# Cross attention's output projection: from eight feature tiles to a sum over heads in four PSUM banks

## What was changed

The projection is summed head by head. For head h one chunk of `w_xo` (128 rows x 1024 columns) is multiplied with that head's output, for all eight output tiles at once, into the four `big` banks (two tiles each): the function `wide`, which the feed-forward layers use already. It runs in the same loop as the heads' chains, one head per turn from turn 4 on. Scores move to the accumulator bank of the head's own query tile, the transposes to `mis` bank 0, and all head outputs to `mis` bank 1. Query tile i waits for the exponential of head i - 2. Chunk splits stand in all eight turns of the loop on ScalarE and VectorE. The residual is added bank by bank at the end (`add_wide`), with the split for the next norm and the sum of squares.

```diff
         def XO(h):
-            return (big[:, 3, 0:T], mis[:, 1, 0:T])[h % 2]
+            return mis[:, 1, 0:T]
+        def XS(h):
+            return acc[:, (TILE["xq"] + h) % 2, :]
...
# TensorE
             def xa_scores(h):
                 pe.wait_ge(acc_free, TILE["xq"] + h + 1)
-                if h >= 2:
-                    pe.wait_ge(sem("xa_p"), h - 1)
                 for tt in range(TT):
-                    ins = pe.matmul(big[:, h % 2, tt * T:tt * T + T], QT[:, h, tt * P:tt * P + P], MK[:, h, :],
+                    ins = pe.matmul(XS(h)[:, tt * T:tt * T + T], QT[:, h, tt * P:tt * P + P], MK[:, h, :],
...
             def xa_out(h):
                 pe.wait_ge(sem("xa_pt"), h + 1)
-                if h >= 2:
-                    pe.wait_ge(yl_ready, Y_BASE["xa"] + h - 1)
+                if h >= 1:
+                    pe.wait_ge(yl_ready, Y_BASE["xa"] + h)
...
+            def wide(c, slot, uh, ul, first, last):
+                chunk_ready(c)
+                for m in range(KD):
+                    o = big[:, m // 2, (m % 2) * T:(m % 2) * T + T]
+                    ins = three(o, slot, m * P, uh, ul, first and m % 2 == 0, last)
+                    if last and m in (1, 3, 5):
+                        ins.then_inc(sem("bank_done"), 1)
+                ins.then_inc(w_used, 1)
+
-            for i in range(XA_HEADS + 3):
+            for i in range(2 * XA_HEADS):
                 if i < XA_HEADS:
+                    if i >= 2:
+                        pe.wait_ge(sem("xa_p"), i - 1)
                     tile(START["xq"] + i, TILE["xq"] + i, XH, XL, ...)
...
-                if i >= 3:
+                if 3 <= i <= XA_HEADS + 2:
                     xa_out(i - 3)
-            for i in range(4):
-                c = START["xo"] + i
-                chunk_ready(c)
-                for m in range(2):
-                    t = TILE["xo"] + 2 * i + m
-                    acc_ready(t)
-                    for k in range(4):
-                        if i == 0 and m == 0:
-                            pe.wait_ge(yl_ready, Y_BASE["xa"] + k + 1)
-                        ins = three(acc[:, t % 2, 0:T], c % SPL, (4 * m + k) * P, YH[:, k], YL[:, k], k == 0, k == 3)
-                    ins.then_inc(sem("xo_half") if m == 0 else w_used, 1)
+                if i >= XA_HEADS:
+                    h = i - XA_HEADS
+                    pe.wait_ge(yl_ready, Y_BASE["xa"] + h + 1)
+                    wide(START["xo"] + h, (START["xo"] + h) % SPL, YH[:, h], YL[:, h], h == 0, h == XA_HEADS - 1)
...
# ScalarE
-            for i in range(XA_HEADS + 3):
-                if i < XA_HEADS:
-                    sp.to(START["xq"] + i + 1 + AHEAD)
+            for i in range(2 * XA_HEADS):
+                sp.to(START["xq"] + i + 1 + AHEAD)
...
-            for i in range(4):
-                sp.to(START["xo"] + i + 1 + AHEAD)
-                prep_one("ff", 2 * i)
-                prep_one("ff", 2 * i + 1)
+            prep("ff")
...
# VectorE
+            def add_wide(c, layer, ready, count=1, norm=None, summed=False):
+                def x_lows(k0):
+                    for k in (k0, k0 + 1):
+                        x_low(norm, k)
+                    if summed:
+                        for k in (k0, k0 + 1):
+                            add_square(norm, k)
+                for b in range(4):
+                    if b < 3:
+                        dve.wait_ge(sem("bank_done"), 3 * layer + b + 1)
+                    else:
+                        used(c)
+                    x = X[:, 2 * b:2 * b + 2, :].rearrange("p k t -> p (k t)")
+                    dve.tensor_tensor(x, big[:, b, :], x, ALU.add).then_inc(ready, count)
+                    if norm is not None and b > 0:
+                        x_lows(2 * b - 2)
+                if norm is not None:
+                    x_lows(KD - 2)
+
-            for i in range(XA_HEADS + 3):
+            for i in range(2 * XA_HEADS):
...
+                sp.to(START["xq"] + i + 1 + AHEAD)
                 if i < XA_HEADS:
-                    sp.to(START["xq"] + i + 1 + AHEAD)
                     used(START["xq"] + i)
...
-            for i in range(4):
-                dve.wait_ge(sem("xo_half"), i + 1)
-                residual(TILE["xo"] + 2 * i, 2 * i, "ff")
-                sp.to(START["xo"] + i + 1 + AHEAD)
-                used(START["xo"] + i)
-                residual(TILE["xo"] + 2 * i + 1, 2 * i + 1, "ff")
-                after_residual(2 * i, "ff")
-                after_residual(2 * i + 1, "ff")
+            add_wide(START["xo"] + XA_HEADS - 1, 0, x_ready, 2, norm="ff", summed=True)
...
# host: the order of the weights in the stream
-              _outer(a["w_xo"][0], 8).reshape(4, 2, P, 512).transpose(0, 2, 1, 3).reshape(4, P, CH),
+              _rows(a["w_xo"][0]),
```

More of the change, by code:

```diff
@@ L219, in program @@
         for name, count in [("xbc", 6), ("q", 4), ("k", 4), ("z", 4), ("v", 2), ("mem_k", 4), ("mem_v", 2),
-                            ("w_out", 8), ("xq", 4), ("xo", 8), ("ff", FF_TILES), ("pw1", 16), ("pw2", 8),
+                            ("w_out", 8), ("xq", 4), ("ff", FF_TILES), ("pw1", 16), ("pw2", 8),
                             ("ffn0", 2 * UP_TILES), ("nsa_kc", 2), ("nsa_vc", 2), ("nsa_ks", 2), ("nsa_kw", 2),
@@ L1099, in xa_turn @@
                     for tt in range(TT):
-                        ins = pe.transpose(big[:, 2, m * T + tt * P:m * T + tt * P + P],
+                        ins = pe.transpose(mis[:, 0, m * T + tt * P:m * T + tt * P + P],
                                            SEG_P(h)[:, tt, m * P:m * P + P], con("ident"))
@@ L1153, in _ @@
             pe.wait_ge(u_low, 1)
-            wide(C0 + 2, (C0 + 2) % SPL, 0, True, False)
+            wide(C0 + 2, (C0 + 2) % SPL, UH[:, 0], UL[:, 0], True, False)
             S = 6
@@ L1161, in _ @@
                     pe.wait_ge(u_low, t * 6 + j)
-                    wide(t * 12 + (C0 + 2 * j), (C0 + 2 * j) % SPL, (j - 1) % 2, False, False)
+                    wide(t * 12 + (C0 + 2 * j), (C0 + 2 * j) % SPL, UH[:, (j - 1) % 2], UL[:, (j - 1) % 2], False, False)
             for j in range(26, FF_TILES):
@@ L1165, in _ @@
                 pe.wait_ge(u_low, j)
-                wide(C0 + 2 * j, (C0 + 2 * j) % SPL, (j - 1) % 2, False, False)
+                wide(C0 + 2 * j, (C0 + 2 * j) % SPL, UH[:, (j - 1) % 2], UL[:, (j - 1) % 2], False, False)
             pe.wait_ge(u_low, FF_TILES)
-            wide(C0 + 2 * FF_TILES - 1, (C0 + 2 * FF_TILES - 1) % SPL, (FF_TILES - 1) % 2, False, True)
+            wide(C0 + 2 * FF_TILES - 1, (C0 + 2 * FF_TILES - 1) % SPL, UH[:, (FF_TILES - 1) % 2], UL[:, (FF_TILES - 1) % 2], False, True)
             sum_squares("final")
@@ L1227, in step @@
                     pe.wait_ge(u_low, uc)
-                    wide(c + 2, (cs + 2) % SPL, us % 2, first, False)
+                    wide(c + 2, (cs + 2) % SPL, UH[:, us % 2], UL[:, us % 2], first, False)
                 for t, js in turns_of_up(pe):
@@ L1234, in ffn @@
                 c = C0 + 3 * UP_TILES - 1
-                wide(c, c % SPL, (UP_TILES - 1) % 2, False, True)
+                wide(c, c % SPL, UH[:, (UP_TILES - 1) % 2], UL[:, (UP_TILES - 1) % 2], False, True)
             ffn(0)
@@ L1364, in xa_exp @@
                 for tt in range(TT):
-                    ch.add(act.activation(SEG_P(h)[:, tt, :], big[:, h % 2, tt * T:tt * T + T], ACT.Exp,
+                    ch.add(act.activation(SEG_P(h)[:, tt, :], XS(h)[:, tt * T:tt * T + T], ACT.Exp,
                                           bias=XSTAT[:, 0, h % 2, tt:tt + 1], accum_out=XSTAT[:, 1, h % 2, tt:tt + 1]))
@@ L1377, in _ @@
                     act.wait_ge(sem("xa_t"), h + 1)
-                    act.activation(XPT(h).rearrange("p m t -> p (m t)"), big[:, 2, :],
+                    act.activation(XPT(h).rearrange("p m t -> p (m t)"), mis[:, 0, :],
                                    ACT.Copy).then_inc(sem("xa_pt"), 1)
-                if i >= 3:
+                if 3 <= i <= XA_HEADS + 2:
                     h = i - 3
@@ L1757, in _ @@
                     dve.wait_ge(sem("xa_s"), h + 1)
-                    dve.tensor_reduce(XSTAT[:, 0, h % 2, :], big[:, h % 2, :].rearrange("p (a m) -> p a m", a=2), AX,
+                    dve.tensor_reduce(XSTAT[:, 0, h % 2, :], XS(h).rearrange("p (a m) -> p a m", a=2), AX,
                                       ALU.max, negate=True).then_inc(sem("xa_nm"), 1)
-                if i >= 3:
+                if 3 <= i <= XA_HEADS + 2:
                     h = i - 3
@@ L1805, in _ @@
             sp.to(START["pw1"] + AHEAD)
[L1807 to L1823, removed]
+            add_wide(C0 + 2 * FF_TILES - 1, 1, sem("x_res"))
             rstd_done("final")
@@ L1954, in ffn @@
                 if i == 0:
-                    add_wide(C0 + 3 * UP_TILES - 1, 1, x_ready, 2, norm="mix2_1")
+                    add_wide(C0 + 3 * UP_TILES - 1, 2, x_ready, 2, norm="mix2_1")
                 else:
```

(2 more changed lines are left out.)

## The program it belongs to

```python
def memory_cross_attention(hn, mem, g_mem, w_q, w_k, w_v, w_o):
    ...
    logits = jnp.einsum("bshd,bmhd->bhsm", q, k) * (1.0 / math.sqrt(XA_HEAD_DIM))
    p = jax.nn.softmax(logits, axis=-1)
    o = jnp.einsum("bhsm,bmhd->bshd", p, v).reshape(b, s, XA_DIM).astype(hn.dtype)
    return o @ w_o.astype(hn.dtype)      # 4 heads of 128 features, w_o is 512 x 1024

h = h + memory_cross_attention(rmsnorm(h, norm_xa_g[l]), mem, ...)
h = h + sqrelu_mlp(rmsnorm(h, norm_ff_g[l]), w_ff1[l], w_ff2[l])
```

## The kernel as it stood

| what | value |
|---|---|
| median of 3 runs | 1143.38 us (1142.57 to 1145.54) |
| profiled execution: time, span | 1141.42 us, 1139.6 us |
| TensorE matmul busy | 1076.3 us (94%) |
| VectorE busy | 788.4 us (69%) |
| ScalarE busy | 534.6 us (47%) |
| mean granted TensorE clock | 0.988 |
| chain that ended last | TensorE 77%, VectorE 13%, ScalarE 5% |

### Profiler output for the unedited kernel

One profiled execution on the slowest core, in us unless ns is written; L12 is line 12 of the kernel. 1 busy time (PEld: TensorE's weight loads), 2 busy tenths in 40 slices (PEclk: granted clock), 3 DMA queues, 4 the chain that ended last, 5 costly groups with the idle time before them and its releaser, 6 DMA issues.

```text
span 1139.6 us, 22909 instructions
## 1 busy us (share of the span) xinstructions
PE 1076.3 (94%) x8721; PEld 1023.1 (90%) x8721; DVE 788.4 (69%) x1314; ACT 534.6 (47%) x917; POOL 122.7 (11%) x140
## 2 busy tenths in 40 slices
PE   5999889799999989997999999997989999999998
PEld 4999679699999989877999999996878999999998
DVE  4876667655567767685776776759866667777676
ACT  5453555544443453217644444455435545444442
POOL 0060020011123300002001001040110000100100
PEclk9999999899999999999999999999999999999999
DMA  8563205255554634221565555663530025655551
GB/s 316 153 195 99 94 21 184 76 177 183 183 175 158 205 117 149 75 76 57 165 204 184 175 192 186 179 166 117 186 111 1 2 75 172 198 176 192 181 184 61
DMA packets 46438, 165.25 MB, mean 145 GB/s; under 512 B 5153, under 2 KB 6177, under 8 KB 46241
## 3 DMA queue, kind: packets, MB, share of 16 engines
q1 hardware_dynamic: 45216, 163.24, 45.1%
q10 hardware_dynamic: 1152, 1.05, 0.4%
HBM read 162.17 MB, written 1.05 MB: 143 GB/s over the span
## 4 chain that ended last, share of the span: by engine, by line
PE 77%; DVE 13%; ACT 5%; issue 3%; POOL 1%; DMA 1%; DVEq 0%; SPq 0%; ACTq 0%
PE acc L876 15%; PE acc L878 14%; PE acc L877 14%; PE big L876 6%; PE big L878 6%; PE big L877 6%; DVE WL L1504 4%; PE mis L884 2%; DVE CD L1871 2%; PE acc L480 2%; ACT WH L1254 2%; PE big L451 1%; PE acc L937 1%; PE acc L938 1%; PE acc L939 1%
## 5 line engine op out<-in xcount | busy, mean ns | idle before, releaser
L1504 DVE TENSOR_TENSOR WL<-WR,WH 128x1024 fp32r<-128x1024 f32 x302 | 378.8, 1269 | 148.4 <-ACT WH L1254 139.2
L876 PE MATMUL acc<-XH,WH 128*128 128x256 f32 x1392 | 404.8, 291 | 20.7 <-DVE WL L1504 13.2
L878 PE MATMUL acc<-XH,WL 128*128 128x256 f32 x1392 | 395.4, 284 | 0.0
L877 PE MATMUL acc<-XL,WH 128*128 128x256 f32 x1392 | 395.1, 284 | 0.0
L1254 ACT ACTIVATE WH<-WR 128x1024 fp32r<-128x1024 f32 x302 | 312.2, 1051 | 126.0 <-PE acc L878 82.7
L876 PEld LDWEIGHTS acc<-XH,WH 128*128 128x128 f32 x1392 | 268.2, 193 | 25.3 <-issue 17.8
L877 PEld LDWEIGHTS acc<-XL,WH 128*128 128x128 f32 x1392 | 267.8, 192 | 1.3
L878 PEld LDWEIGHTS acc<-XH,WL 128*128 128x128 f32 x1392 | 267.8, 192 | 0.0
L876 PE MATMUL big<-UH,WH 128*128 128x256 f32 x608 | 170.9, 281 | 0.9 <-POOL UL L1990 0.8
L877 PE MATMUL big<-UL,WH 128*128 128x256 f32 x608 | 169.6, 279 | 0.0
L878 PE MATMUL big<-UH,WL 128*128 128x256 f32 x608 | 169.6, 279 | 0.0
(11 more groups left out here) (296 smaller groups left out, 1294.7 us busy)
## 6 DMA issues: line engine op xcount, KB each, us to landing
WR<-weights SPq DMA_DIRECT2D x302, 512.0 KB, 3.6
X<-x_t SPq DMA_DIRECT2D x4, 256.0 KB, 6.2
MEM<-mem_t SPq DMA_DIRECT2D x1, 1024.0 KB, 9.7
result_t<-X SPq DMA_DIRECT2D x4, 256.0 KB, 2.2
CON<-constants SPq DMA_DIRECT2D x1, 896.0 KB, 11.8
CBUF<-KCV ACTq DMA_DIRECT2D x4, 128.0 KB, 5.4
CBUF<-KCV ACTq DMA_DIRECT2D x4, 127.5 KB, 6.5
SML<-small_weights SPq DMA_DIRECT2D x1, 480.0 KB, 14.2
```

Of the source, the lines that this page charges most:

```text
L876: pe.matmul(out, wh, hi, start=start, stop=False, skip_group_check=True)
L877: pe.matmul(out, wh, lo, start=False, stop=False, skip_group_check=True)
L878: return pe.matmul(out, wl, hi, start=False, stop=stop, skip_group_check=True)
L1504: dve.tensor_tensor(WL[:, cs % SPL], WR[:, cs % RAW], WH[:, cs % SPL].bitcast(F32), ALU.subtract).then_inc(w_low, 1)
```

## A guess before measuring

TensorE was taken to bound the kernel around the change, except in the attention's softmax chain. Overlap -6, tile waits +3, splits +1 and tail +6 gave +4 us on 1143.4, so 1147.5 us, range 1142 to 1152 us.

## Timing with the edit

Change in run time: +0.26%.

The changed kernel takes 1145.63 us (median of 16 runs, 1143.90 to 1150.17) beside 1143.24 us for the kernel before (16 runs): a ratio of 1.0026, with a 95% interval of 1.0018 to 1.0035. That is about 3 us slower (2 to 4). The profiled execution has a span of 1143.6 us.

The account below looks back on a forecast made before the run.

Parts of the forecast that it names:

- slower by over 0.3%: Whole kernel: the outcome given chance 0.56, beside 0.29 for within 0.3% and 0.15 for faster by over 0.3%.
- The tail: After the last projection chunk: residual adds, lows and squares in a row on VectorE, about 8 us, 2 hidden: +6 us.
- The overlap: Attention's softmax chain: two of four projection chunks fill TensorE's idle and slow-clock time, some 6 of 7.1 us back.
- the tile waits: Query tiles 2 and 3 wait for exponentials of heads 0 and 1; about 3 us reach the softmax chain.
- weight splits between the heads: Weight splits stand between the softmax steps of heads 2 and 3: another 1 us.
- the clock in the heads' part: Softmax chain: the first projection chunk starts at the low clock, so not all 7.1 us come back.
- The other side: Projection work keeps the clock high, tile waits vanish, 7 us return against 3: 1139 us; faster by over 0.3%, chance 0.15.
- nothing is made up: Feed-forward stage behind the change: full of TensorE work, so it makes up none of the loss.

## Looking back

### Why the prediction was right

The forecast was 1147.5 us, slower by 4 us, from a sum of -6 + 3 + 1 + 6. The kernel came out at 1145.63 us, slower by 3 us (2 to 4), inside the range of 1142 to 1152 us and in the direction foretold. The chance given most weight, slower by over 0.3%, was narrowly missed: the ratio is 1.0026. The tail, the largest cost, was right in size and cause; that the other terms added up to about the right sum was partly luck.

The numbers below are read from one stretch of the traces, from the sum-of-squares matmul of the norm in front of query tile 1 to the first sum of the feed-forward layer. It took 45.93 us before and 49.11 us after.

**The main cause is the serial tail.** When the projection is summed head by head, no bank is finished before the last chunk, and the residual adds, the lows for the next norm and the sum of squares stand in one row on VectorE behind it. From the projection's end to the norm's sum of squares the changed kernel takes 8.65 us where the kernel before took 3.23. With the new projection and the old order of the heads, so no overlap at all, the same part took 8.64 us. Moving one chunk split from ahead of that row to behind it shortened the part by 1.68 us, and handing the seven adds of squares to TensorE shortened it by 1.31 us. TensorE's clock is not the cause: with the scores moved back out of the accumulator it stayed at 1.00 through the tail, and the part still took 8.47 us, with VectorE's row at 8.95 us as in the changed kernel.

**The tail's size: right, by a slightly different sum.** The forecast took about 8 us of work, 2 us of it hidden, so +6. Measured was a row of 8.95 us on VectorE with 0.54 us of it hidden, +5.4 us to the norm's sum and +0.5 us behind it. Less was hidden because a chunk split stood ahead of the first add, which began at 223.27 us, 0.54 us before the projection ended; without that split in front the first add began 1.5 us earlier, counted from the stretch's start. The forecast had named the splits only inside the heads' part. It also took the adds at 3.4 us, their time before; as four of 128x512 in place of eight of 128x256 they took 2.7 us (4 x 0.683).

**The overlap and the tile waits: the net right by luck, the terms not.** The forecast had -6 us for the projection work put into the idle heads' part, +3 us for query tiles 2 and 3, which wait for exponentials because the scores lie in their accumulator bank, and +1 us for weight splits between the heads: a net of -2. The projection's end came 2.71 us earlier. But 1.41 us of this is no overlap: the kernel with the new projection behind the old order of the heads gained it too, since its projection no longer waits for splits between its chunks, and the forecast had no such term. Against that kernel the overlap gave 1.30 us as it stands and 2.98 us with the scores moved back out of the accumulator, so without the tile waits. The term of -6 us was thus the most mis-sized: some 3 us were shown, with whatever the splits cost still in them. The tile waits cost 1.7 us at the projection's end, and 2.2 us of the whole stretch, although tile 3 began 3.8 us late. The share of the splits (+1 us in the forecast) was not tried by itself.

**The step that failed in its mechanism is the clock in the heads' part.** The forecast had the first projection chunk start at the low clock. In the changed kernel the granted clock stayed at 1.00 there and the chunk took 3.22 us. With the tile waits the idle pieces were 1.92 us or less; without them one piece of 2.77 us was back, the clock behind it averaged 0.71 and the chunk took 4.58 us. So a part of what the waits cost came back as clock, and removing them gave less than their delay. The low clock turned up in the tail, where it had not been expected: 0.60 on average from 225.0 to 233.1 us. It cost there about 0.5 us: with the scores moved back out of the accumulator, where the clock stayed at 1.00, the time up to the norm's sum was 0.18 us shorter and from there to the first feed-forward sum 0.36 us shorter.

**The other side can be reached, but not on the way that was named.** The forecast's strongest way to a faster kernel, 1139 us, was that 7 us of overlap return against 3 us while the tile waits vanish. That sum leaves out most of the tail: -7 + 1 + 6 makes no gain, and with the tile waits alone taken away the kernel took 1142.86 us, as before (ratio 0.9993, 0.9979 to 1.0007). With the scores out of the accumulator, the last split moved behind the tail and the squares on TensorE, the kernel took 1139.47 us (0.9971 of before, 0.9957 to 0.9986); that this is the number named was luck. So the overlap is worth having, and its price was the tail and, second, the accumulator bank lent to the scores.

**After the stretch nothing is made up**, as forecast: the unedited change measured 3.0 us and, in a second measurement, 3.5 us over before, and its stretch 3.18 us. The edited kernels' whole times came some 2 us lower than their stretches. A higher granted clock outside the stretch accounts for some 0.5 to 1.9 us of that, by an estimate from all their executions; what raised it was not explained.

### What to carry to other kernels

A sum that finishes all its outputs together is only worth its overlap if what reads the outputs is short: price the work that used to run under the sum as one row on its engine, with whatever stands ahead of it in that engine's order. When scratch data moves into a bank that the main stream uses, the stream inherits the scratch data's last reader, and that reader can be two engines away. Idle time of TensorE is not a fixed cost. In the heads' part, four idle pieces of 0.64 to 1.92 us went with a granted clock of 1.00, and one of 2.77 us was followed by 0.71, so a wait that is taken away can return less than its length. This is no rule to plan by: in the tail the low clock came behind idle pieces of 1.35 us and less.

### What the runs showed of the hardware

The clock of the tail was not set by the tail's own work alone. The changed kernel and the one with the scores moved back out of the accumulator have the same instructions in the same order there, with waits for the same lows. The granted clock of this tail was 0.60 in one (225.0 to 233.1 us, down to 0.50 from 227 to 233 us) and 1.00 in the other (222.6 to 231.0 us); the two traces of the unedited change show the low clock at the same place.

The Trainium skill, TensorE: Matmul & The Clock Gate, section "What's actually happening", says that the throttled clock is the default state and that activity releases it, with 1.2 and 2.4 GHz as the two levels. The traces agree on two levels, one half of the other: the granted clock is 0.50 in the low stretch, with starts 0.21 us apart, and 1.00 in the projection, with starts 0.12 us apart. What of the earlier work decides the level of a stretch like this tail, no run here shows.

On VectorE the next instruction started 0.33 us after the start of a 128x256 add of 0.42 us when nothing held it, so a row of them is shorter than the sum of its durations: the changed kernel's tail took 8.95 us from its first add to its last square, some short waits included, where the single durations add up to 9.5 us (4 adds of 0.683, 8 lows of 0.479, 7 squares of 0.42).
